# The RMS norms of a two-block transformer kernel: a row of scales by column, or two columns spread by TensorE

## Chip, cores and metric

One NeuronCore of a Trainium2 chip runs the whole program; the other cores are idle. The metric is device time in microseconds (us) of that core, from the first to the last instruction of one execution.

## What is computed

Two transformer blocks run in a row on 256 tokens of width 1024, in float32. The first block has sparse attention, a dense feed-forward part, a second attention (three branches, with a shared key/value projection `kv`), and a mixture of 8 experts; the second takes a context of 256 more tokens, has an mLSTM and a Fourier mixer, and a mixture of 16 experts. What matters here is the normalisation that stands ahead of nearly every part:

```
def rmsnorm(x, g):
    xf = x.astype(F32)
    y = xf * lax.rsqrt(jnp.mean(xf * xf, axis=-1, keepdims=True) + RMS_EPS)
    return (y * g.astype(F32)).astype(x.dtype)

def modulate(u, shift, scale):
    return u * (1.0 + scale[:, None, :]) + shift[:, None, :]
```

The mean goes over the 1024 channels of a token: each token has one scale. The gains and shifts go by channel.

## The kernel before

The activations are held transposed: `hT`, `uT`, `sq`, `yT`, `ctxT` are 128 partitions x 8 blocks x 256 tokens, channels in partitions, tokens along the row. The engines' programs are written out by hand, one function per engine, and every order is that of the code; semaphores tie them. TensorE's results go in turn to five PSUM banks (`open_job` on TensorE, `next_job` on the taker), banks 0 and 4 to 7 are used by hand in attention and feed-forward. SP streams the weights through six slots of 2 MB in a fixed order, each load waiting until the slot's former weights are used up.

A norm is in three programs. ScalarE (`norm`, L1290 to L1299) squares the 8 blocks in 4 instructions, waits for TensorE and takes a square root. TensorE (`norm`, L493 to L500) multiplies the squares by a matrix of ones, which gives the mean in all 128 partitions at once: 8 matmuls of 256 columns, which the trace shows as 16 records. VectorE (`norm`, L1603 to L1608) takes the reciprocal of the 128x256 root and scales the 8 blocks (`scaled`, L1601: block x gain column x scale row); ScalarE adds the shift (`shift`, L1312), block by block, and the projections on TensorE start block by block behind that.

```
mm = pe.matmul(b[:, 0:T], ones[:], sq[:, k, :], ...)                     # TensorE, L499
act.activation(root[:], b[:, 0:T], ACT.Sqrt, bias=epsc[:, 0:1])          # ScalarE, L1299
V(dve.reciprocal(rstd[:], root[:]))                                      # VectorE, L1606
```

There are nine such norms. In the order of the program: norm 0 ahead of the first attention (while the first weights land), norm 1 ahead of the dense feed-forward part, norm 2 ahead of the `kv` projection, norm 3 ahead of the router of the first mixture, norm 4 (final gain of block one, L2080 to L2084), the context norm (TensorE L1096, ScalarE L1503 and L1505, VectorE L2092), norm 5 ahead of block two, norm 6 of the mixer's output `yT` (`norm_residual`, L2213 to L2223), and norm 7 ahead of the second router. Behind norm 3 TensorE's program has `ada2_columns` (L489): 48 transposes of 2x128 rows of the second block's modulation, and then the router (L694). After the last mixture the kernel has one more norm that already works by token in two columns (L1278, L1575, L2251); the change leaves it alone.

ScalarE's functions live in tables; a load (`ACT_TABLE_LOAD`) stands ahead of an instruction whose function isn't in the current one.

Of the kernel before, what the change touches and what calls it, by code (L numbers as in the profile page):

```python
# [74 lines left out]
def program(nc, A, out):  # L75
    with ExitStack() as ctx:
# [3 lines left out]
        def sem(name):  # L80
            return ctx.enter_context(nc.semaphore(name))
# [145 lines left out]
        s_hT = sem("h_ready")  # L227
        s_ang = sem("angles_ready"); s_trig = sem("trig_ready")
        s_sq = sem("squares_ready"); s_shift = sem("blocks_shifted"); s_norm = sem("normed"); s_part = sem("blocks_scaled")
        s_sqc = sem("context_squares"); s_normc = sem("context_normed")  # L230
        s_rope = sem("roped")
        s_relused = sem("relu_used")
# [142 lines left out]
        def b3(ap, a):  # L375
            return ap.rearrange("p (a n) -> p a n", a=a)
# [48 lines left out]
            return mods[:, 112:208].rearrange("p (a w) -> p a w", w=2)[:, KT * i:KT * i + KT, which]  # L425

        ctx_sq = ar(6160, 2048).rearrange("p (k n) -> p k n", k=KT)
        root_c, rstd_c = trig[:, 0, :], trig[:, 1, :]

        def acc0(c):  # L430
            return ar(8192 + 512 * (c - FIRST) if c < 7 else 10240 + 512 * (c - 7), 512)
# [16 lines left out]
        def _(pe):  # L448
# [44 lines left out]
            def norm():  # L493
                b, _ = open_job(pe, "ms", "A")
                norm.n += 1
                for k in range(KT):
                    if k % 2 == 0:
                        pe.wait_ge(s_sq, 4 * norm.n - 3 + k // 2)
                    mm = pe.matmul(b[:, 0:T], ones[:], sq[:, k, :], start=(k == 0), stop=(k == KT - 1))  # L499
                mm.then_inc(res, 1)  # L500
            norm.n = 0

            def shifted(base, k):

# [396 lines left out]
            for j in range(4):  # L901
                mm = pe.transpose(b[:, P * j:P * j + P], tmp[:, 0, P * j:P * j + P], ident)
            mm.then_inc(res, 1)

            def index_scores(i0, i1):

# [52 lines left out]
            for n in range(2):  # L959
                w = chunk(f"wout.{n}")  # L960
                for i in range(2):
# [3 lines left out]
                    if 2 * n + i:  # L965
                        c = 6 + 2 * n + i
                        column_sums(c + 1 - FIRST, acc0(c), 4 * c)
            norm()

            settle()  # L970
            ffn(static_names("ffn", 6), 0, HALVES0, uT, 8)
# [28 lines left out]
                rows_to_columns(r, m)  # L1000
            pe.wait_ge(s_y, 1)
            norm()

            w = chunk("wkv.0")
            proj("raw", "A", w, 0, 2, uk, base=16)
# [64 lines left out]
            for n in range(2):  # L1070
# [2 lines left out]
                    proj("mix", "V", w, 256 * i, 2, oT)  # L1073
                frees(f"bout.{n}")
            norm()
            ada2_columns()
            router(uT, "router", E1, 32)
            routing(0, uT)
# [11 lines left out]
                    mm.then_inc(res, 1)  # L1090
            frees("ctx2")
            norm()
            b, _ = open_job(pe, "msc", "A")
            pe.wait_ge(s_sqc, 1)
            for k in range(KT):
                mm = pe.matmul(b[:, 0:T], ones[:], ctx_sq[:, k, :], start=(k == 0), stop=(k == KT - 1))  # L1096
            mm.then_inc(res, 1)
            norm()
            pe.wait_ge(s_normc, 1)
            w = chunk("win2.0")  # L1100
            for j in range(MH):
# [147 lines left out]
            for n in range(2):  # L1249
# [8 lines left out]
                    mm.then_inc(res, 1)  # L1258
                frees(f"out2.{n}")
            norm()  # L1260
            norm()
            router(uT, "router2", 20, 56)
            routing(1, uT)
            settle()
# [19 lines left out]
        def _(act):  # L1284
            def copy_job(label, dst, view):

                b = next_job(act, label, "A")
                act.activation(dst, view(b), ACT.Copy).then_inc(act_took, 1)  # L1288

            def norm(X, ready):  # L1290

                if norm.n:
                    act.wait_ge(s_norm, norm.n)
                norm.n += 1
                for i in range(4):
                    act.wait_ge(*ready(i))
                    act.activation(sq[:, 2 * i:2 * i + 2, :], X[:, 2 * i:2 * i + 2, :], ACT.Square).then_inc(s_sq, 1)
                b = next_job(act, "ms", "A")
                act.activation(root[:], b[:, 0:T], ACT.Sqrt, bias=epsc[:, 0:1]).then_inc(act_took, 1)  # L1299

            norm.n = 0

            def h_pairs(v):

                return lambda i: (s_hT, 4 * v - 3 + i)
# [128 lines left out]
            act.wait_ge(s_pack, 16)  # L1434
            co = OFF["c"][0]
            act.activation(cact[:], pack[:, co:co + 3 * KT], ACT.Silu).then_inc(s_cact, 1)
            norm(hT, h_pairs(1))
            copy_job("mrow", tmp[:, 0, :], lambda b: b)
            shift(uT, M(0), s_norm)
# [21 lines left out]
            raws(7)  # L1461
            copy_job("v", vt[:, 0], lambda b: b3(b, 2))
            attention("dsa")
            norm(hT, h_pairs(2))
            shift(uT, M(3), s_norm)
            silu(0, HALVES0)
            for r, m in rounds():
                act.wait_ge(s_rsum, r + 1)
                act.activation(sum_rows[r][0:32 * m, :], psum[0:32 * m, 1 + r % 3, :], ACT.Copy).then_inc(s_rcopy, 1)
            norm(hT, h_pairs(3))  # L1470
            shift(uk, M(12))
            shift(uT, M(6), s_norm)
# [17 lines left out]
            b = next_job(act, "gates", "A")  # L1490
            act.activation(gates[:], b[:, 0:96].rearrange("p (t n) -> p t n", t=2), ACT.Sigmoid).then_inc(act_took, 1)
            attention("nsa")
            norm(hT, h_pairs(4))
            shift(uT, M(9), s_norm)
            act.dma_start(sincos[:], A["sincos"][:, :, :]).then_inc(s_sc, 16)
# [2 lines left out]
            routing(0)  # L1498
            act.wait_ge(s_tab, 1)
            first_mixture()  # L1500
            norm(hT, h_pairs(5))
            act.wait_ge(s_ctxT, 1)
            act.activation(ctx_sq, ctxT, ACT.Square).then_inc(s_sqc, 1)  # L1503
            b = next_job(act, "msc", "A")
            act.activation(root_c, b[:, 0:T], ACT.Sqrt, bias=epsc[:, 0:1]).then_inc(act_took, 1)  # L1505
            norm(hT, h_pairs(6))
            shift(ctxT, M2(0, 1), s_normc)
            shift(uT, M2(0, 0), s_norm)
# [45 lines left out]
            act.activation(cols[:, 0:8], cols[:, 0:8], ACT.Sqrt, bias=epsc[:, 0:1]).then_inc(s_std, 1)  # L1554
            for i in range(2):
                copy_job("fT", uf[:, 2 * i:2 * i + 2, :], lambda b: b3(b, 2))
            for i in range(4):
                copy_job("y", yT[:, 2 * i:2 * i + 2, :], lambda b: b3(b, 2))
            norm(yT, lambda i: mark["y"][i])
# [20 lines left out]
        def _(dve):  # L1580
# [17 lines left out]
            def scaled(dst, X, g, r):  # L1598

                for k in range(KT):  # L1600
                    stt(dst[:, k, :], X[:, k, :], g[:, k:k + 1], r, ALU.mult, ALU.mult).then_inc(s_part, 1)  # L1601

            def norm(n, X, outs):  # L1603

                dve.wait_ge(*mark["ms"][n])
                V(dve.reciprocal(rstd[:], root[:]))  # L1606
                for dst, g in outs:
                    scaled(dst, X, g, rstd[:])  # L1608
                count[s_norm] = count.get(s_norm, 0) + 1

            def mods_from(n, chunks, src0, w, bias, rep):
# [24 lines left out]
            def G(i):  # L1636
                return gsc[:, KT * i:KT * i + KT]
# [439 lines left out]
                    b = next_job(dve, "xT", "V")  # L2077
                    V(dve.tensor_copy(ctxT[:, 4 * g:4 * g + 4, P * t:P * t + P], b3(b, 4)), dve_took)
            dve.sem_inc(s_ctxT, 1)
            dve.wait_ge(*mark["ms"][4])  # L2080
            V(dve.reciprocal(rstd[:], root[:]))
            for k in range(KT):
                ins = stt(uT[:, k, :], hT[:, k, :], pk("final_gain")[:, k:k + 1], rstd[:], ALU.mult, ALU.mult)
            N(ins, s_norm)  # L2084

            dve.wait_ge(s_norm, 5)
# [1 line left out]
            for i in range(4):  # L2088
                V(tt(hT[:, 2 * i:2 * i + 2, :], uT[:, 2 * i:2 * i + 2, :], sincos[:, 2 * i:2 * i + 2, :], ALU.add))
                dve.sem_inc(s_hT, 1)  # L2090
            dve.wait_ge(*mark["msc"][0])
            V(dve.reciprocal(rstd_c, root_c))  # L2092
            scaled(ctxT, ctxT, G(6), rstd_c)
            norm(5, hT, [(uT, G(5))])
            V(dve.memset(xm[:], 0.0), s_pad)

# [115 lines left out]

            def norm_residual(n, X, g):  # L2213

                dve.wait_ge(*mark["ms"][n])
                V(dve.reciprocal(rstd[:], root[:]))
                V(tt(xn[:], X[:], bc(rstd[:], KT), ALU.mult))
                for k in range(KT):
                    ins = stt(hT[:, k, :], xn[:, k, :], g[:, k:k + 1], hT[:, k, :], ALU.mult, ALU.add)
                    if k % 2:  # L2220
                        V(ins)
                        dve.sem_inc(s_hT, 1)
                dve.sem_inc(s_norm, 1)  # L2223
# [254 lines left out]
```

## Time and profile before

| | |
|---|---|
| median of 3 runs | 2227.4 us (2223.37 to 2228.73) |
| the profiled execution | 2224.47 us; its span 2222.4 us |
| TensorE matmul busy | 2059.5 us, 93% of the span |
| VectorE, ScalarE busy | 596.2 us (27%), 406.1 us (18%) |
| granted TensorE clock | mean 0.966 |
| weights and other data read | 638.68 MB, 288 GB/s over the span |

The profile gives, of one execution, what each engine did when. PE is TensorE, PEld its weight loads (which overlap), DVE VectorE, ACT ScalarE; L499 is line 499 of the kernel. PEclk is the clock that TensorE was granted, 1.00 for 2.4 GHz and 0.50 for 1.2 GHz. The chain of waits goes back from the last instruction, at each step to what released it; what lies on it sets the end.

### The profile page before, as it was taken

The page shows a single profiled execution, that of the slowest core. Times are in us where ns is not written, and L with a number is a line of the kernel's source. Part 1 is how long each engine was busy: PE and PEld are TensorE (multiplying, and loading weights), DVE is VectorE, ACT ScalarE, POOL GpSimd, SP SyncE. Part 2 cuts the span into 40 slices and gives each one's busy share as a digit, 9 for nine tenths or more (in the row PEclk, how much of TensorE's full clock was granted, in tenths as well). Part 3 has the DMA queues.
Part 4 walks back from the last instruction along what each step waited for, and adds up shares of the span by engine and source line. Part 5 has one row for each costly group of instructions (what it writes and reads, how often), then busy time and mean ns, then how long its engine had stood idle before and what let it go on. Part 6 is the DMA issues. An engine that isn't in the chain of part 4 may idle for free.

```text
span 2222.4 us, 75430 instructions
## 1 busy us (share of the span) xinstructions
PE 2059.5 (93%) x34412; PEld 1795.4 (81%) x34412; DVE 596.2 (27%) x1360; ACT 406.1 (18%) x812; POOL 11.9 (1%) x20
## 2 busy tenths in 40 slices
PE   5977999999999999999999999999997987899998
PEld 3766888878647899999898989898986776787776
DVE  2577543341442201010101010101006252322222
ACT  2142000020453201111111111111113422211111
POOL 0000000000010000000000000000000000000000
PEclk8999999989889799999999999999999998899999
DMA  9725988643475499999999999999991200499996
GB/s 326 263 99 194 345 306 325 227 146 119 171 257 198 177 393 333 395 350 384 395 386 395 389 394 391 394 391 394 393 393 39 76 26 13 184 400 409 411 404 251
DMA packets 253306, 640.83 MB, mean 288 GB/s; under 512 B 15152, under 2 KB 21424, under 8 KB 247984
## 3 DMA queue, kind: packets, MB, share of 16 engines
q1 hardware_dynamic: 252384, 634.93, 76.0%
q10 hardware_dynamic: 848, 4.84, 0.6%
q8 instruction: 54, 0.88, 0.2%
q14 instruction: 20, 0.16, 0.0%
HBM read 638.68 MB, written 1.05 MB: 288 GB/s over the span
## 4 chain that ended last, share of the span: by engine, by line
PE 70%; DMA 20%; DVE 5%; ACT 2%; SPq 2%; issue 1%; DVEq 0%; POOLq 0%; POOL 0%; ACTq 0%
PE psum L757 23%; DMA ring<-in_moe_w_up 13%; PE psum L515 8%; DMA ring<-in_w_up 5%; PE psum L657 4%; PE psum L642 3%; PE psum L666 3%; PE psum L860 3%; PE psum L737 2%; SPq L2302 2%; PE psum L851 2%; PE psum L874 1%; PE psum L475 1%; PE psum L810 1%; PE psum L1256 1%; PE psum L1107 1%
## 5 line engine op out<-in xcount | busy, mean ns | idle before, releaser
L757 PE MATMUL psum<-uT,ring 128*64 128x80 f32 (+1 forms) x14336 | 563.6, 237 | 23.6 <-DMA ring<-in_moe_w_up 21.5
L757 PEld LDWEIGHTS psum<-uT,ring 128*64 128x64 f32 x14336 | 532.3, 137 | 53.0 <-DMA ring<-in_moe_w_up 37.0
L757 PE MATMUL psum<-arena,ring 128*64 128x80 f32 (+1 forms) x7168 | 269.7, 236 | 0.2 <-issue 0.2
L757 PEld LDWEIGHTS psum<-arena,ring 128*64 128x64 f32 x7168 | 264.1, 137 | 0.3 <-issue 0.3
L1780 DVE TENSOR_TENSOR arena<-arena,psum 128x288 f32<-128x288 f32 x56 | 25.5, 454 | 729.1 <-PE psum L757 729.1
L1407 ACT ACTIVATE arena<-psum 128x384 f32<-128x384 f32 x56 | 27.5, 492 | 696.6 <-PE psum L757 696.6
L1626 DVE SCALAR_TENSOR_TENSOR arena<-ring,cact,arena 128x512 f32<-128x512 f32 x168 | 126.2, 751 | 5.7
L515 PE MATMUL psum<-uT,ring 128*128 128x256 f32 (+1 forms) x496 | 114.1, 391 | 3.9 <-ACT uT L1312 3.6
L515 PEld LDWEIGHTS psum<-uT,ring 128*128 128x128 f32 (+1 forms) x496 | 95.7, 195 | 22.1 <-issue 7.8
L515 PE MATMUL psum<-arena,ring 128*128 128x256 f32 x384 | 86.2, 386 | 4.9 <-ACT arena L1312 3.6
L657 PE MATMUL psum<-uT,ring 128*128 128x256 f32 x352 | 79.7, 386 | 9.8 <-DMA ring<-in_ffn_w_gate 9.8
L515 PEld LDWEIGHTS psum<-arena,ring 128*128 128x128 f32 x384 | 73.7, 193 | 16.0 <-issue 3.9
L851 PEld LDWEIGHTS psum<-uT,ring 128*64 128x64 f32 x2432 | 73.9, 138 | 13.1 <-issue 12.3
L657 PEld LDWEIGHTS psum<-uT,ring 128*128 128x128 f32 x352 | 68.2, 194 | 19.7 <-issue 10.1
L860 PE MATMUL psum<-uT,ring 128*64 128x64 f32 x2432 | 74.9, 223 | 6.1 <-DMA ring<-in_w_up 6.1
L860 PEld LDWEIGHTS psum<-uT,ring 128*64 128x64 f32 x2432 | 72.5, 138 | 7.5 <-DMA ring<-in_w_up 7.5
L666 PE MATMUL psum<-uT,ring 128*128 128x256 f32 x352 | 77.8, 379 | 0.0
L642 PE MATMUL psum<-arena,ring 128*128 128x256 f32 x352 | 77.6, 379 | 0.0
L851 PE MATMUL psum<-uT,ring 128*64 128x64 f32 x2432 | 74.4, 222 | 1.6 <-DMA ring<-in_w_gate 0.8
L1288 ACT ACTIVATE arena<-psum 128x512 f32<-128x512 f32 (+2 forms) x61 | 33.7, 552 | 226.6 <-PE psum L515 111.9
L642 PEld LDWEIGHTS psum<-arena,ring 128*128 128x128 f32 x352 | 66.9, 190 | 9.1
L666 PEld LDWEIGHTS psum<-uT,ring 128*128 128x128 f32 x352 | 66.9, 190 | 9.1
(420 smaller groups left out, 2048.6 us busy)
## 6 DMA issues: line engine op xcount, KB each, us to landing
ring<-in_moe_w_gate SPq DMA_DIRECT2D x224, 512.0 KB, 11.0
ring<-in_moe_w_up SPq DMA_DIRECT2D x224, 512.0 KB, 9.8
ring<-in_moe_w_down SPq DMA_DIRECT2D x224, 512.0 KB, 11.1
ring<-in_w_ada SPq DMA_DIRECT2D x36, 2048.0 KB, 14.2
ring<-in_w_up SPq DMA_DIRECT2D x19, 2048.0 KB, 11.2
ring<-in_w_down SPq DMA_DIRECT2D x19, 2048.0 KB, 9.8
ring<-in_w_gate SPq DMA_DIRECT2D x19, 2048.0 KB, 10.5
ring<-in_ffn_w_gate SPq DMA_DIRECT2D x5, 2048.0 KB, 7.9
```

The costliest lines, as they stand in the source:

```text
L515: mm = pe.matmul(b[0:rows, T * j:T * j + T], wt[:, k, c0 + P * j:c0 + P * j + rows], X[:, k, :], start=(k == 0), stop=(k == kt - 1))
L642: mm = pe.matmul(psum[:, 4 + j // 2, T * (j % 2):T * (j % 2) + T], down.w[:, 2 * (h % 2) + f, P * j:P * j + P], hid[:, h % 2, f, :], start ...
L657: mm = pe.matmul(psum[:, h % 2, T * f:T * f + T], ffn.g[:, k, 256 * (h % 2) + P * f:256 * (h % 2) + P * f + P], X[:, k, :], start=(k == 0) ...
L666: mm = pe.matmul(psum[:, 2 + h % 2, T * f:T * f + T], ffn.u[:, k, 256 * (h % 2) + P * f:256 * (h % 2) + P * f + P], X[:, k, :], start=(k = ...
L737: mm = pe.matmul(psum[HD * hc:HD * hc + HD, k // 4, N * (k % 4):N * (k % 4) + N], by_token[:, t, P * k + HD * hc:P * k + HD * hc + HD], M. ...
L757: mm = pe.matmul(out(HD * hc), w[:, c0 + HD * hc:c0 + HD * hc + HD], x, skip_group_check=True, **kw)
L851: mm = pe.matmul(psum[HD * hc:HD * hc + HD, 0, N * f:N * f + N], w[:, k, o:o + HD], M.xg[:, k, :], start=(k == 0), stop=(k == KT - 1), ski ...
L860: mm = pe.matmul(psum[HD * hc:HD * hc + HD, 1, N * f:N * f + N], w[:, k, o:o + HD], M.xg[:, k, :], start=(k == 0), stop=(k == KT - 1), ski ...
L1288: act.activation(dst, view(b), ACT.Copy).then_inc(act_took, 1)
L1407: act.activation(M.silu[:, 0, :], psum[:, 0, 0:4 * N], ACT.Silu).then_inc(M.sg, 1)
L1626: V(stt(acc, w[:, k, :], cact[:, k:k + 1], acc, ALU.mult, ALU.add), s_acc if k == KT - 1 else None)
L2302: sp.dma_start(dst, w.rearrange("e (k p) n -> p (e k) n", p=P)).then_inc(M.land[i], 16)
```

## The change

The sums are now taken with the squares as the stationary operand and one column of ones as the moving one: 16 matmuls of 128x1 per norm, into two columns of 128 partitions (token in partition). Root and reciprocal go over 128x2. Then TensorE spreads the two columns back to a row: a column, broadcast to 128x128, times the identity, once for each half of the tokens, into PSUM bank 6 (bank 7 for the context). VectorE's scaling reads that bank. The same is done in all nine norms. ScalarE gets a one-element square root ahead of six of the norms (0 to 4 and 6), so that the table is loaded there.

```diff
@@ TensorE
                 for k in range(KT):
                     if k % 2 == 0:
                         pe.wait_ge(s_sq, 4 * norm.n - 3 + k // 2)
-                    mm = pe.matmul(b[:, 0:T], ones[:], sq[:, k, :], start=(k == 0), stop=(k == KT - 1))
+                    for t in range(NT):
+                        mm = pe.matmul(b[:, t:t + 1], sq[:, k, P * t:P * t + P], ones[:, 0:1], start=(k == 0 and t == 0),
+                                       stop=(k == KT - 1), skip_group_check=True)
                 mm.then_inc(res, 1)
...
+            def spread(by_token, bank):
+
+                spread.n += 1
+                pe.wait_ge(s_rstd, spread.n)
+                for t in range(NT):
+                    mm = pe.matmul(psum[:, bank, P * t:P * t + P], by_token[:, t:t + 1].to_broadcast([P, P]), ident,
+                                   start=True, stop=True)
+                mm.then_inc(s_spread, 1)
...
             norm()
+            spread(rstd_t, 6)
             ada2_columns()
             router(uT, "router", E1, 32)
@@ ScalarE
+            def load_root_table():
+
+                act.activation(cols[:, 87:88], epsc[:, 0:1], ACT.Sqrt)
...
-                act.activation(root[:], b[:, 0:T], ACT.Sqrt, bias=epsc[:, 0:1]).then_inc(act_took, 1)
+                act.activation(root_t, b[:, 0:NT], ACT.Sqrt, bias=epsc[:, 0:1]).then_inc(act_took, 1)
@@ VectorE
+            def token_scales(ready, root, scales, bank):
+
+                dve.wait_ge(*ready)
+                V(dve.reciprocal(scales, root), s_rstd)
+                dve.wait_ge(s_spread, count[s_rstd])
+                return psum[:, bank, 0:T]
+
             def norm(n, X, outs):
 
-                dve.wait_ge(*mark["ms"][n])
-                V(dve.reciprocal(rstd[:], root[:]))
+                r = token_scales(mark["ms"][n], root_t, rstd_t, 6)
                 for dst, g in outs:
-                    scaled(dst, X, g, rstd[:])
+                    scaled(dst, X, g, r)
```

TensorE's order around norm 3, before (L515 is the output projection ahead of it, L499 the sums, L489 `ada2_columns`, L694 the router, L706 the transposes behind it):

```order
216 L515 MATMUL psum<-arena,ring 128x256 x64
217 L499 MATMUL psum<-sq,onesk 128x256 x8
218 L489 MATMUL psum<-pack,tmp 128x2 x8
...
226 L489 MATMUL psum<-pack,trig 128x2 x4
227 L694 MATMUL psum<-pack,uT 128x8 x16
228 L706 MATMUL psum<-pack,uT 128x128 x16
```

And now (L529 is that projection, L502 the sums, L512 the spread, L491 `ada2_columns`, L708 the router):

```order
219 L529 MATMUL psum<-arena,ring 128x256 x64
220 L502 MATMUL psum<-onesk,sq 128x1 x16
221 L512 MATMUL psum<-pack,cols 128x128 x2
222 L491 MATMUL psum<-pack,tmp 128x2 x8
...
230 L491 MATMUL psum<-pack,trig 128x2 x4
231 L708 MATMUL psum<-pack,uT 128x8 x16
232 L720 MATMUL psum<-pack,uT 128x128 x16
```

The 48 transposes followed the sums at once; they now stand behind the spread, which waits for VectorE's reciprocal.

TensorE's order at norm 4, the context norm and norm 5, before (L1089 transposes the context, L499 and L1096 are the sums, L1107 is the first projection of block two):

```order
281 L1089 MATMUL psum<-pack,ring 128x128 x16
282 L499 MATMUL psum<-sq,onesk 128x256 x8
283 L1096 MATMUL psum<-arena,onesk 128x256 x8
284 L499 MATMUL psum<-sq,onesk 128x256 x8
285 L1107 MATMUL psum<-uT,ring 128x256 x8
```

And now:

```order
285 L1107 MATMUL psum<-pack,ring 128x128 x16
286 L502 MATMUL psum<-onesk,sq 128x1 x16
287 L512 MATMUL psum<-pack,cols 128x128 x2
288 L1116 MATMUL psum<-onesk,arena 128x1 x16
289 L512 MATMUL psum<-pack,cols 128x128 x2
290 L502 MATMUL psum<-onesk,sq 128x1 x16
291 L512 MATMUL psum<-pack,cols 128x128 x2
292 L1130 MATMUL psum<-uT,ring 128x256 x8
```

Three rows of 256-column sums became three rows of single-column sums, each with a spread that waits for VectorE behind it, ahead of the next sums.

## Rows read from the trace of the kernel before

**Rows 1.** The page's chain of waits: shares of the span by engine.

```profile
PE 70%; DMA 20%; DVE 5%; ACT 2%; SPq 2%; issue 1%; DVEq 0%; POOLq 0%; POOL 0%; ACTq 0%
```

**Rows 2.** The chain in order of time, at norm 2: start, length, what.

```profile
455.98 5.44 PE psum L499 x16
...
462.01 1.76 DVE rstd L1606
...
464.97 1.10 PE psum L515 x4
```

**Rows 3.** The timeline at the kernel's last norm: start, length, engine, line.

```profile
2212.96 3.63 PE L1278 MATMUL psum<-onesk,sq 128*128 128x1 f32 x32
2216.63 0.26 ACT L1575 ACTIVATE cols<-psum,epsc 128x2 f32<-128x2 f32 x1 [3.06 <-PE psum L1278]
2216.92 0.17 DVE L2251 RECIPROCAL cols<-cols 128x2 f32<-128x2 f32 x1 [4.51 <-ACT cols L1575]
```

**Rows 4.** The chain in order of time, at norm 0.

```profile
42.41 0.65 PE psum L902 x4
...
43.69 1.76 DVE rstd L1606
```

**Rows 5.** The timeline at norm 1.

```profile
199.65 0.48 DVE L1661 SCALAR_TENSOR_TENSOR hT<-psum,mods,hT 128x256 f32<-128x256 f32 x1 [0.30 <-PE psum L515]
...
201.39 1.28 ACT L1299 ACT_TABLE_LOAD   x1
203.59 0.47 ACT L1299 ACTIVATE root<-psum,epsc 128x256 f32<-128x256 f32 x1 [0.92 <-PE psum L499]
...
205.96 0.48 DVE L1601 SCALAR_TENSOR_TENSOR uT<-hT,gsc,rstd 128x256 f32<-128x256 f32 x1
```

**Rows 6.** The chain in order of time, behind norm 1.

```profile
199.99 13.10 DMA ring<-in_ffn_w_gate
```

**Rows 7.** Stretches: us, busy PE, PEld, DVE, ACT, POOL, then PEclk, DMA share, GB/s.

```profile
450.00:456.00 6.00, 6.00 (x27) 5.37 (x25) 1.22 (x3) 3.95 (x6) 0.00 (x0) 0.50 1.10 353
456.00:459.50 3.50, 3.50 (x9) 2.78 (x10) 1.23 (x7) 0.00 (x0) 0.00 (x0) 0.50 1.05 384
459.50:461.50 2.00, 1.90 (x9) 1.34 (x7) 0.00 (x0) 0.06 (x1) 0.00 (x0) 0.99 0.83 304
...
717.40:720.00 2.60, 2.60 (x49) 2.57 (x48) 2.00 (x2) 0.47 (x1) 0.00 (x0) 1.00 1.05 404
...
722.50:727.50 5.00, 5.00 (x24) 5.00 (x25) 2.02 (x13) 2.36 (x4) 0.00 (x0) 0.50 0.58 197
...
2213.00:2216.60 3.60, 3.59 (x34) 3.50 (x32) 0.00 (x0) 0.56 (x1) 0.00 (x0) 1.00 0.02 5
```

**Rows 8.** The chain in order of time, at norm 3.

```profile
713.97 3.47 PE psum L499 x16
...
722.43 5.29 PE psum L694 x24
727.72 3.51 PE psum L706 x16
```

**Rows 9.** The chain in order of time, from the context norm to norm 5.

```profile
1680.61 5.39 PE psum L1096 x16
...
1686.40 0.63 ACT sq L1297
...
1687.16 3.71 PE psum L499 x16
...
1691.37 3.19 ACT arena L1312 x8
...
1695.32 2.05 PE psum L1107 x4
```

**Rows 10.** The chain in order of time, at norms 6 and 7.

```profile
1859.23 3.71 PE psum L499 x16
...
1872.52 5.45 PE psum L499 x16
```

More of the change, by code:

```diff
@@ L229, in program @@
         s_sq = sem("squares_ready"); s_shift = sem("blocks_shifted"); s_norm = sem("normed"); s_part = sem("blocks_scaled")
+        s_rstd = sem("scales_by_token"); s_spread = sem("scales_spread")
         s_sqc = sem("context_squares"); s_normc = sem("context_normed")
@@ L427, in program @@
         ctx_sq = ar(6160, 2048).rearrange("p (k n) -> p k n", k=KT)
-        root_c, rstd_c = trig[:, 0, :], trig[:, 1, :]
+        root_t, rstd_t = cols[:, 92:94], cols[:, 94:96]
+        root_c, rstd_c = cols[:, 80:82], cols[:, 82:84]
         def acc0(c):
@@ L498, in norm @@
                         pe.wait_ge(s_sq, 4 * norm.n - 3 + k // 2)
-                    mm = pe.matmul(b[:, 0:T], ones[:], sq[:, k, :], start=(k == 0), stop=(k == KT - 1))
+                    for t in range(NT):
+                        mm = pe.matmul(b[:, t:t + 1], sq[:, k, P * t:P * t + P], ones[:, 0:1], start=(k == 0 and t == 0),
+                                       stop=(k == KT - 1), skip_group_check=True)
                 mm.then_inc(res, 1)
             norm.n = 0
+            def spread(by_token, bank):
[5 more added lines that the diff above has]
+                mm.then_inc(s_spread, 1)
+            spread.n = 0
             def shifted(base, k):
@@ L968, in _ @@
             norm()
+            spread(rstd_t, 6)
             settle()
@@ L1002, in _ @@
             norm()
+            spread(rstd_t, 6)
             w = chunk("wkv.0")
@@ L1075, in _ @@
             norm()
+            spread(rstd_t, 6)
             ada2_columns()
@@ L1092, in _ @@
             norm()
+            spread(rstd_t, 6)
             b, _ = open_job(pe, "msc", "A")
@@ L1095, in _ @@
             for k in range(KT):
-                mm = pe.matmul(b[:, 0:T], ones[:], ctx_sq[:, k, :], start=(k == 0), stop=(k == KT - 1))
+                for t in range(NT):
+                    mm = pe.matmul(b[:, t:t + 1], ctx_sq[:, k, P * t:P * t + P], ones[:, 0:1], start=(k == 0 and t == 0),
+                                   stop=(k == KT - 1), skip_group_check=True)
             mm.then_inc(res, 1)
+            spread(rstd_c, 7)
             norm()
+            spread(rstd_t, 6)
             pe.wait_ge(s_normc, 1)
@@ L1260, in _ @@
             norm()
+            spread(rstd_t, 6)
             norm()
+            spread(rstd_t, 6)
             router(uT, "router2", 20, 56)
@@ L1436, in _ @@
             act.activation(cact[:], pack[:, co:co + 3 * KT], ACT.Silu).then_inc(s_cact, 1)
+            act.wait_ge(consts, 1)
+            load_root_table()
             norm(hT, h_pairs(1))
@@ L1463, in _ @@
             attention("dsa")
+            load_root_table()
             norm(hT, h_pairs(2))
@@ L1469, in _ @@
                 act.activation(sum_rows[r][0:32 * m, :], psum[0:32 * m, 1 + r % 3, :], ACT.Copy).then_inc(s_rcopy, 1)
+            load_root_table()
             norm(hT, h_pairs(3))
@@ L1492, in _ @@
             attention("nsa")
+            load_root_table()
             norm(hT, h_pairs(4))
@@ L1500, in _ @@
             first_mixture()
+            load_root_table()
             norm(hT, h_pairs(5))
@@ L1504, in _ @@
             b = next_job(act, "msc", "A")
-            act.activation(root_c, b[:, 0:T], ACT.Sqrt, bias=epsc[:, 0:1]).then_inc(act_took, 1)
+            act.activation(root_c, b[:, 0:NT], ACT.Sqrt, bias=epsc[:, 0:1]).then_inc(act_took, 1)
             norm(hT, h_pairs(6))
@@ L1556, in _ @@
                 copy_job("fT", uf[:, 2 * i:2 * i + 2, :], lambda b: b3(b, 2))
+            load_root_table()
             for i in range(4):
@@ L2079, in _ @@
             dve.sem_inc(s_ctxT, 1)
-            dve.wait_ge(*mark["ms"][4])
-            V(dve.reciprocal(rstd[:], root[:]))
+            r = token_scales(mark["ms"][4], root_t, rstd_t, 6)
             for k in range(KT):
-                ins = stt(uT[:, k, :], hT[:, k, :], pk("final_gain")[:, k:k + 1], rstd[:], ALU.mult, ALU.mult)
+                ins = stt(uT[:, k, :], hT[:, k, :], pk("final_gain")[:, k:k + 1], r, ALU.mult, ALU.mult)
             N(ins, s_norm)
@@ L2090, in _ @@
                 dve.sem_inc(s_hT, 1)
-            dve.wait_ge(*mark["msc"][0])
-            V(dve.reciprocal(rstd_c, root_c))
-            scaled(ctxT, ctxT, G(6), rstd_c)
+            scaled(ctxT, ctxT, G(6), token_scales(mark["msc"][0], root_c, rstd_c, 7))
             norm(5, hT, [(uT, G(5))])
@@ L2213, in norm_residual @@
             def norm_residual(n, X, g):
-                dve.wait_ge(*mark["ms"][n])
-                V(dve.reciprocal(rstd[:], root[:]))
-                V(tt(xn[:], X[:], bc(rstd[:], KT), ALU.mult))
+                r = token_scales(mark["ms"][n], root_t, rstd_t, 6)
+                V(tt(xn[:], X[:], bc(r, KT), ALU.mult))
                 for k in range(KT):
```

## The prediction

> **What bounds the kernel.** I read the chain of waits first, because it says which engine sets the end: 70% of it is TensorE, 20% DMA, and 5% VectorE [rows 1]. Nine norms on the path of a kernel of 2224 us can only matter through the few microseconds in which TensorE has nothing else, so I then followed the chain in order of time through each of them. Norm 2 is typical [rows 2]: sums 5.44 us, then root, reciprocal of 1.76, first scaled block, first shift, and the projection starts 3.5 us after the sums ended. The reader should see that root plus reciprocal are only 2.2 us of that, and that the sums are as long as everything behind them. Next, how fast TensorE runs there, from the table of stretches [rows 7]: its granted clock has two levels, 1.00 (2.4 GHz) and 0.50 (1.2 GHz). From 450 to 456 it did nearly only matmuls of 4 and 2 columns, at 0.50. The sums of 256 columns began at 456, still at 0.50, and 3.5 us later the grant was 1.00. So the wide sums do two things, and the second is not in the code: they form the mean, and the grant rose while they ran.
>
> **Parts that shrink.** The change's new forms already stand in the trace, at the kernel's last norm [rows 3]: root of 128x2 0.26 us against 0.47 for 128x256 [rows 5], reciprocal 0.17 against 1.75 [rows 2, 4]. That saves 0.21 + 1.58 = 1.8 us per norm where both are on the path.
>
> **Parts that are added.** The spread is two matmuls of 128x128, four records. Four transposes of the same size took 0.65 us at 1.00 [rows 4]; with the hand-overs to TensorE and back I take 0.7. At 0.50 the sixteen of L706 took 3.51, 0.22 each [rows 8]: four of them, 0.9, and the 0.2 of pipeline that remains of 0.65 after four of 0.11, give 1.15 with hand-overs. Net, root to scaling: 1.1 us gained at 1.00, 0.65 at 0.50. VectorE's scaling now reads PSUM; an instruction of that form with a PSUM operand took 0.48, like the scaling from SBUF [rows 5], so nothing is added; at most a few hundredths for each of the 72 blocks, 1 to 2 us in all, which I keep for the upper end.
>
> **The sums.** At 1.00, thirty-two single-column records took 3.63 us [rows 3], sixteen of 256 columns 3.47 to 3.71 [rows 8, 10]: no difference, because each record now waits for its own 128-column weight load. At 0.50, twenty-four records of 8 columns took 5.29, 0.22 each [rows 8], so thirty-two take 7.1. The Trainium skill (TensorE: Matmul & The Clock Gate, "Back-to-back issue gap") lets a matmul of up to 64 columns start about every 25 ns; by that alone the sums would shrink to 0.8 us. The row says 0.11 each, so the sum goes by the row.
>
> What matters is the level. The narrow matmuls in these rows never saw it rise: 450 to 456 at 0.50, the router of 8 columns 722.5 to 727.5 at 0.50 [rows 7]. Single-column sums behind wide work stayed at 1.00 for their 3.6 us at the very end of the kernel [rows 7], so a level already high isn't lost at once. I therefore take: a norm that starts at 0.50 stays there through its sums and its spread; one that starts at 1.00 has its sums mostly at 1.00 and its spread at 0.50.
>
> **Norm by norm**, against the profiled execution:
> - Norm 0: sums and root hide behind the first weights; the reciprocal at 43.69 is on the path [rows 4]. 1.58 less, spread 0.7 more: -0.9.
> - Norm 1: TensorE then waits for a weight load issued at 199.99 that lands at 213.1 [rows 6], far behind the scaling at 206 [rows 5]. 0, either way.
> - Norm 2: starts at 0.50. Sums 7.1 for 5.44 [rows 2], +1.65; less 0.65: +1.0. If the level rose as before: -1.1.
> - Norm 3: sums 3.5 at 1.00, half a microsecond more if the level drops under them. Then order counts. The 48 short transposes filled the wait for the reciprocal, 2.6 us at 1.00 [rows 7]. Now they stand behind the spread: root, reciprocal, hand-overs 0.5, spread 0.9, transposes 2.6 at 1.00 or 5.2 at 0.50 if their weight loads double as the others do, router 32 x 0.22 = 7.05. From the end of the sums at 717.4: 717.4 + 0.5 (sums) + 0.5 + 0.9 + 5.2 + 7.05 = 731.6, where the router ended at 727.7 [rows 8]: +3.9. With all up to the router at 1.00: 717.4 + 0.5 + 0.45 + 2.6 + 7.05 = 728.0, +0.3. I take +3.5, near the upper end, since nothing in that stretch is wide.
> - Norms 4, context, 5, chained through three engines in order. The context's sums start when ScalarE has squared the context, 1680.5; at 0.50 they end at 1687.6. Root and reciprocal 0.5, the spread 0.9 on TensorE ahead of norm 5's sums: these run 1689.0 to 1696.1 (before 1687.16 to 1690.87 [rows 9]). ScalarE's root 0.3 stands ahead of the 3.2 us of context shifts, then the first shift of `uT` with its hand-overs, 0.7: the first projection at 1700.3, before 1695.3 [rows 9]. +5.0. All at 1.00: norm 5's squares begin at 1686.4 [rows 9], a quarter of a microsecond earlier with a shorter root, so -0.3. I take +4.5, since the sums of norm 4 may leave the level high for a moment.
> - Norm 6: starts at 1.00 [rows 10], 3.71 us; the sums may lose up to 1 us, the rest gains 0.65 to 1.1: 0. Whole at 0.50: +2.9.
> - Norm 7: starts at 0.50, 5.45 [rows 10]. +1.65 - 0.65 = +1.0. If the level rose as before: -1.1.
> - Table loads: the load at 201.39 ended at 202.67, the root waited for TensorE until 203.59 [rows 5]; so in all five that stand ahead of a root. Loading early is worth 0, and the load's cover (ScalarE waiting for `hT`) is there too. The Trainium skill (ScalarE: Activation LUTs, "What ACT_TABLE_LOAD costs") counts 2.66 us for each switch, with a drain. By that, the root at 203.59 came 2.2 us after the load began and could not have started yet; the trace shows no drain behind the load.
>
> Sum: -0.9 + 0 + 1.0 + 3.5 + 4.5 + 0 + 1.0 = **+9.1 us**. Nothing downstream absorbs it: weights of both mixtures are released by TensorE's own progress, so DMA waits move with it. 2224.5 becomes 2233.6. The median of the runs lies 2.9 above the profiled execution: 2236.5.
>
> **Rivals.**
> *The level holds up (ends not slower).* The single-column sums raise or keep the level as the wide ones do, and the shorter pauses of TensorE save some of the slow starts behind norms. For: the last norm's sums at 1.00 [rows 7]. Against: two long narrow stretches at 0.50. Lower ends of the list: -0.9 - 1.1 + 0.3 - 0.3 - 1.1 - 1.1 = -4.2, 2223.2; with three slow starts of about 3 us spared, 1.5 us each, -8.7, 2218.7. It decides where sums that begin at 0.50 end in less than 6 us. Chance 0.15.
> *The order is cheap.* The transposes of `ada2_columns` don't slow down, and half of the sums find the level high: norm 3 +0.3 to +1, context and norm 5 +2.5: about +4.5, 2232. Chance 0.23.
> *Everything slow.* Norm 3 at +5, norm 6 at +2.9, PSUM reads dearer by 1: about +14, 2241.5. Chance 0.15.
> *Weight loads hide under single-column matmuls*, as the 25 ns would have it. Each norm's sums would end 2.8 us earlier; with the squares of the last pair as the limit, 1 to 2 us for seven norms, about -12, 2215.5. The row of 3.63 us speaks against it. The Trainium skill's rule above is this one. Chance 0.02.
> *The change doesn't do what it says* holds for the table part only, worth 0 above.
>
> **How the numbers follow.** Forecast 0.45. A measurement can tell about 0.3% from no change, 6.7 us. Slower by more: forecast 0.45 less a tail of 0.03, all slow 0.15, and 0.03 of the cheap order: 0.60. Faster by more: the weight-load rival 0.02 and the better half of the first, 0.06: 0.08. The rest, 0.32, within. The range goes from 2225 (most of the first rival left out) to 2243 (all slow, plus 1.5 by which the median of three runs moved).
>
> **What would show it.** Right: in the profile after, the sums that begin at 0.50 (norms 2, 5 and 7, the context's) take near 7 us, with the grant at 0.50 throughout; the 48 transposes end near 724, and the router near 731; the first projection of block two starts 4 to 5 us later after norm 4's sums than before; the chain at norm 2 shows root 0.26, reciprocal 0.17, spread near 1.1. Wrong: those sums end in 5.5 us or less, or the grant rises inside them; or the mean grant of the whole run is not below 0.966.

## The result, and the profile after

| | before | after |
|---|---|---|
| median, 22 runs of each | 2227.85 us (2223.22 to 2232.08) | 2233.98 us (2227.19 to 2242.82) |
| ratio | | 1.0026, interval 1.0015 to 1.0037 |
| the profiled execution | 2224.47 us, span 2222.4 | 2233.69 us, span 2231.9 |
| granted TensorE clock, mean | 0.966 | 0.957 |

The change makes the kernel slower, by 6 us, near the 0.3% from which a difference counts. Measured again on another chip (below) it was 1.0033, 1.0016 to 1.0051. The span of the profiled execution moved by 9.5 us. The page's head after:

```profile
span 2231.9 us, 75805 instructions
...
PE 2079.8 (93%) x34592; PEld 1822.7 (82%) x34592; DVE 581.7 (26%) x1360; ACT 404.7 (18%) x818; POOL 11.8 (1%) x20
...
PEclk9988999989899899999999999999997997899999
```

VectorE is busy 14.5 us less, as the short reciprocals promise, and TensorE 20 us more, for the same number of tokens. The chain in order of time (start, length, what) at norm 2, which [rows 2] show before:

```profile
453.43 6.93 PE psum L502 x32
...
460.38 0.27 ACT cols L1328
...
460.75 0.18 DVE cols L1642
...
460.96 1.24 PE psum L512 x4
...
463.47 0.77 PE psum L529
```

Root, reciprocal and spread together end 1.8 us after the sums, the projection starts 3.1 us after them (3.5 before). But the sums take 6.93 us, where 256 columns took 5.44. At norm 3 (before: [rows 8]):

```profile
714.28 3.48 PE psum L502 x32
...
718.30 0.71 PE psum L512 x4
719.01 3.88 PE psum L491 x48
722.89 6.93 PE psum L708 x32
```

The sums at the high level take 3.48 us, as before (3.47). The router ends 15.5 us after the sums began, where it was 13.75. From norm 4 to the first projection of block two (before: [rows 9]):

```profile
1672.39 3.43 PE psum L1107 x16
1675.81 3.77 PE psum L502 x32
...
1681.81 6.97 PE psum L1116 x32
...
1689.32 1.22 PE psum L512 x4
1690.55 6.63 PE psum L502 x32
...
1701.42 2.90 PE psum L1130 x6
```

29.0 us, where before 24.25 lay between 1671.07 and 1695.32. And at norms 6 and 7 (before: [rows 10]):

```profile
1866.42 3.72 PE psum L502 x32
...
1879.27 6.97 PE psum L502 x32
...
1889.28 7.00 PE psum L708 x32
```

Why 3.5 in one place and 7 in another, of the same 32 records? The table of stretches (us, then busy PE, PEld, DVE, ACT, POOL, then the granted clock, DMA share, GB/s), after:

```profile
42.00:62.00 20.00, 17.07 (x78) 13.99 (x79) 4.43 (x12) 7.00 (x13) 0.00 (x0) 1.00 0.98 352
453.40:460.40 7.00, 6.95 (x33) 6.86 (x32) 1.23 (x7) 0.02 (x1) 0.00 (x0) 0.50 0.77 281
...
714.30:717.80 3.50, 3.45 (x31) 3.36 (x31) 0.97 (x2) 0.65 (x2) 0.00 (x0) 1.00 0.70 196
718.30:719.00 0.70, 0.70 (x5) 0.58 (x6) 0.00 (x0) 0.00 (x0) 0.00 (x0) 1.00 1.05 410
719.00:722.90 3.90, 3.90 (x50) 3.88 (x49) 3.65 (x12) 3.26 (x8) 0.00 (x0) 0.59 0.65 240
...
1675.80:1679.00 3.20, 3.20 (x31) 3.20 (x30) 0.90 (x2) 0.00 (x0) 0.00 (x0) 0.98 0.00 0
1679.00:1701.40 22.40, 17.82 (x79) 17.01 (x80) 12.07 (x29) 8.47 (x18) 0.00 (x0) 0.50 0.00 0
```

And the stretch from norm 4 to the first projection of block two, and 30 us around norm 7, before:

```profile
1671.00:1695.30 24.30, 16.16 (x64) 13.42 (x65) 18.63 (x31) 10.97 (x20) 0.00 (x0) 0.86 0.06 21
1872.00:1902.00 30.00, 21.16 (x90) 18.39 (x90) 11.77 (x48) 12.84 (x24) 0.00 (x0) 0.67 0.00 1
```

and both after:

```profile
1672.30:1701.40 29.10, 24.43 (x124) 23.63 (x125) 14.84 (x33) 9.08 (x19) 0.00 (x0) 0.56 0.05 20
1872.00:1902.00 30.00, 19.51 (x88) 18.78 (x88) 13.69 (x43) 7.51 (x17) 0.00 (x0) 0.52 0.00 1
```

From 453.4 to 460.4 TensorE is busy 6.95 of 7.0 us, with single-column matmuls and their weight loads, and the grant stays at 0.50 (1.2 GHz) to the end; under the 256 columns of before it rose after 3.5 us [rows 7]. Over the whole stretch from norm 4 to block two the mean grant is 0.56, where it was 0.86; and from 1679 to 1701.4, with TensorE busy 17.8 of 22.4 us, it is 0.50 throughout. The Trainium skill (TensorE: Matmul & The Clock Gate, Part 1) says that "the default state is throttled, and activity releases the throttle". In these rows a TensorE that the profile shows busy was not granted 1.00, so for busy time as the profile counts it they do not bear that sentence out.

Where the 9.5 us of the two profiled executions lie, from starts in the two chains: norm 0 -0.75, norm 2 +1.05, norm 3 +1.8, norms 4 to 5 +4.8, norm 6 -0.45, norm 7 +1.05, together +7.5; outside the norms +2.0. That last is itself a sum of both signs: ahead of norm 0 +0.35, from there to the weights' DMA -2.3, the wait for it +0.15, norm 2 to norm 3 +1.8, norm 3 to norm 4 -0.8, block two to norm 6 +1.1, behind the start of the second router +1.7. Most of the -2.3 lies in the projections behind norm 0, which took 14.05 us for 64 records instead of 15.67, with the grant at 1.00 (first row above) instead of a mean of 0.89.

### The profile page after: what moved, and what is told of

The parts are those of the page before. It is cut to its first block, busy times and chain, and to the rows that moved or that the text cites. A ratio compares the mean times of both kernels' runs of the same rounds, so it can differ in the third digit from the quotient of the medians.

```text
span 2231.9 us, 75805 instructions
## 1 busy us (share of the span) xinstructions
PE 2079.8 (93%) x34592; PEld 1822.7 (82%) x34592; DVE 581.7 (26%) x1360; ACT 404.7 (18%) x818; POOL 11.8 (1%) x20
## 3 DMA queue, kind: packets, MB, share of 16 engines
HBM read 638.68 MB, written 1.05 MB: 287 GB/s over the span
## 4 chain that ended last, share of the span: by engine, by line
PE 70%; DMA 21%; DVE 4%; SPq 2%; ACT 2%; issue 1%; DVEq 0%; POOLq 0%; POOL 0%; ACTq 0%
PE psum L771 23%; DMA ring<-in_moe_w_up 13%; PE psum L529 8%; DMA ring<-in_w_up 6%; PE psum L671 3%; PE psum L656 3%; PE psum L680 3%; PE psum L874 3%; PE psum L751 2%; SPq L2340 2%; PE psum L502 1%; PE psum L1130 1%; PE psum L1279 1%; PE psum L539 1%; PE psum L824 1%; PE psum L477 1%
## 5 line engine op out<-in xcount | busy, mean ns | idle before, releaser
L529 PE MATMUL psum<-uT,ring 128*128 128x256 f32 (+1 forms) x496 | 109.8, 381 | 1.6 <-ACT uT L1341 1.3
L529 PEld LDWEIGHTS psum<-uT,ring 128*128 128x128 f32 (+1 forms) x496 | 92.6, 188 | 18.6 <-issue 5.5
L529 PE MATMUL psum<-arena,ring 128*128 128x256 f32 x384 | 88.0, 391 | 2.7 <-ACT arena L1380 1.4
L529 PEld LDWEIGHTS psum<-arena,ring 128*128 128x128 f32 x384 | 75.0, 196 | 14.1 <-ACT arena L1380 1.8
```

Of the source, the lines that this page charges most:

```text
L529: mm = pe.matmul(b[0:rows, T * j:T * j + T], wt[:, k, c0 + P * j:c0 + P * j + rows], X[:, k, :], start=(k == 0), stop=(k == kt - 1))
```

## Experiments

The theory after the result: what the sums cost is TensorE's level, which does not rise under single-column sums and rose under wide ones. Rivals: that the new order at norm 3 (48 transposes behind the spread) costs the time; that the early table loads matter; that TensorE's path through three chained norms costs it by its spreads. Ratios are to the kernel before, run on the same chip.

| kernel | median, us | ratio | interval |
|---|---|---|---|
| wide sums by token, all norms | 2222.2 | 0.9977 | 0.9966 to 0.9987 |
| the same, second and third time | 2222.8, 2220.0 | 0.9973, 0.9964 | 0.9959 to 0.9987, 0.9950 to 0.9978 |
| the change, spread behind the transposes | 2239.5 | 1.0046 | 1.0024 to 1.0068 |
| before, with early table loads | 2229.1 | 1.0012 | 0.9999 to 1.0024 |
| the change in norms 4, context, 5 only | 2233.0 | 1.0029 | 1.0016 to 1.0042 |
| the change in norms 0 to 3, 6, 7 only | 2230.1 | 1.0020 | 0.9999 to 1.0041 |
| wide sums, norm 3 as before, two times | 2217.6, 2219.6 | 0.9954, 0.9970 | 0.9938 to 0.9970, 0.9956 to 0.9984 |
| wide sums, norms 3, 4, context, 5 as before | 2219.1 | 0.9961 | 0.9945 to 0.9978 |
| wide sums, spread behind the transposes | 2222.8 | 0.9974 | 0.9960 to 0.9989 |
| the change, again | 2234.0 | 1.0033 | 1.0016 to 1.0051 |

### Wide sums: 128 columns of ones instead of one

```diff
-mm = pe.matmul(b[:, t:t + 1], sq[:, k, P * t:P * t + P], ones[:, 0:1], ...)
+mm = pe.matmul(b[:, P * t:P * t + P], sq[:, k, P * t:P * t + P], ones[:], ...)
...
-act.activation(root_t, b[:, 0:NT], ACT.Sqrt, ...)
+act.activation(root_t, b[:, 0:T:P], ACT.Sqrt, ...)
```

The context norm is edited in the same way. Nothing else differs: the same weights are loaded in as many records, root, reciprocal and spread are those of the change, and 127 of the 128 columns that come out are never read. (More columns moved are also more columns written to PSUM; no run tells the two apart.)

> The changed kernel, with 128 columns of ones as the moving operand of the sums in place of one column (same records, same weight loads; the root reads one column of each half). Theory A, the cost is the TensorE clock, which stays at 0.50 under single-column sums: the grant rises inside the sums of norms 2, 5 and 7 and of the context norm; they take 4.5 to 5.7 us in place of 6.6 to 7.0, and the kernel lands 5 to 7 us below the changed one, near 2228. Theory B, the cost is the doubled number of weight loads and the longer row of dependent steps whatever the clock: the sums stay near 7 us and the time near 2234.

It stood below the kernel before all three times, and 14.0 us below the change on the chip where both ran. The first measurement, 2222.2, is also 6 us below the 2228 of theory A, which had the grant right and the gain too small. Norm 7's sums, which the expectation put at 4.5 to 5.7 us, took 6.2, 6.3 and 5.9 in the three traces. Of the third execution, the chain at norm 2:

```profile
452.16 5.41 PE psum L502 x32
...
458.18 0.72 PE psum L512 x4
...
460.17 0.89 PE psum L529 x3
```

and the stretches:

```profile
452.20:455.50 3.30, 3.30 (x17) 3.30 (x18) 1.22 (x7) 1.34 (x3) 0.00 (x0) 0.54 1.10 353
455.50:457.60 2.10, 2.06 (x17) 1.87 (x15) 0.00 (x0) 0.00 (x1) 0.00 (x0) 0.92 1.06 387
...
1664.40:1688.20 23.80, 16.57 (x124) 15.67 (x125) 15.36 (x35) 9.09 (x19) 0.00 (x0) 0.93 0.06 21
```

The grant is 0.50 for most of the first 3.3 us of the sums and 1.00 at their end, and they take 5.4 us instead of 6.9; the spread behind them then runs at 1.00, 0.72 instead of 1.24; the projection starts 8.0 us after the sums' start (10.0 after, 9.0 before). From norm 4 to block two 23.8 us at a mean grant of 0.93, against 29.0, with the same three spreads in the chain: it isn't the spreads as such that cost the time there. The group of the sums' matmuls, first in the change, then here:

```profile
L502 PE MATMUL psum<-onesk,sq x256: 167/343/372, 16.8 to 1885.9; 128*128 128x1 f32 x128
```

```profile
L502 PE MATMUL psum<-onesk,sq x256: 272/275/553, 16.8 to 1870.2; 128*128 128x128 f32 x128
```

(count, then shortest, median and longest in ns.) At the high level a record of 128 columns is longer than the shortest of one column, 272 against 167 ns, but the stream isn't: 32 of either take near 3.5 us at 1.00, about 0.11 us each, and the weight loads, one to a record, fill that time (PEld is busy 3.36 of 3.50 us in the row at 714.3 above). That the loads set the pace is read from these rows; no run changed them alone.

### The order at norm 3

```diff
             norm()
-            spread(rstd_t, 6)
             ada2_columns()
+            spread(rstd_t, 6)
             router(uT, "router", E1, 32)
```

> The changed kernel, with the spread of norm 3 behind the 48 short transposes of ada2_columns on TensorE, as the sums were before. If those transposes ahead of the router are what norm 3 lost: router's end 2 us earlier against the end of the sums (12.0 us after it in the changed kernel, 10.3 before), time 2 us lower. If the spread, now late, costs what the transposes save (they end about 720.5, spread 1.2, first scaled and shifted block 1.1, so the router starts near 722.9 as it does now): 0.

Not faster: neither the 2 us less nor the 0 that was expected. Whether it is slower than the change is not shown, since its interval, from five runs only, overlaps both of the change's. Its chain at norm 3:

```profile
707.39 3.46 PE psum L502 x32
710.86 3.88 PE psum L491 x48
714.74 1.17 PE psum L512 x4
...
717.17 6.97 PE psum L708 x32
```

16.75 us to the router's end, 15.5 in the first execution of the change, where the grant fell at the same place (in the second, below, it fell earlier, and norm 3 took 17.7). The transposes take 3.88 in both, for the grant falls under them in both (means 0.58 and 0.59); but the spread, which stood ahead of the fall and took 0.71, now stands behind it and takes 1.17, and 1.3 us from its end to the router, the first scaled block, are no longer covered. That the transposes hide root and reciprocal, 0.5 us, is worth less than this.

The same move with wide sums:

> Wide sums by token in all norms, and at norm 3 the spread behind the 48 transposes of ada2_columns instead of ahead of them. With single-column sums this order cost about 1.2 us at norm 3 (16.75 against 15.53), since the spread then ran at 0.50. With the grant at 1.00 through transposes and spread, the transposes cover root and reciprocal (0.5 us), and nothing is paid for it: norm 3 near 13.9 us where the wide sums with the spread ahead took 14.4. So 0.5 us below the run with wide sums everywhere if the grant holds to the spread; 0.5 to 1 above it if the grant falls before the spread.

Median 2222.8, beside 2222.8 of the wide sums with the spread ahead: no difference that a run tells. Norm 3 by its trace took 15.0 us, not 13.9:

```profile
709.20 3.57 PE psum L502 x32
712.77 2.63 PE psum L491 x48
715.40 0.65 PE psum L512 x4
...
716.15 0.49 DVE uT L1637
...
716.67 0.52 ACT uT L1341
...
717.32 6.92 PE psum L708 x32
```

The grant held to the spread, and still the router began 8.1 us after the sums' start, where it began after 7.5 in all three traces of the wide sums with the spread ahead: 0.65 us lost by the order. The rest of the distance to 13.9 (the second of those traces) is the router itself, 6.92 us against 6.45; in the first it took 6.92 too, and norm 3 14.4. What the expectation left out: ahead of the transposes, the spread lets them run beside the first scaled and shifted block, 1.3 us of VectorE, ScalarE and hand-overs with the pipeline's end; behind them, that block stands bare. The transposes can cover the roots (0.5 us) or the first scaling and shift (1.3), and these are longer.

### The table loads alone

```diff
+            def load_root_table():
+                act.activation(cols[:, 87:88], epsc[:, 0:1], ACT.Sqrt)
```

The kernel before with this function, its six calls and, ahead of the first, a wait for the constants; everything else unchanged.

> The kernel before, with only the one-element square root that loads the root table early, at the same six places. All theories of the prediction: 0 within 1 us, since each load ended before TensorE's sums did. If a drain of about 1.4 us behind a load were real: norms 1 and 3 would start scaling up to 1 us earlier and the time fall by about 1.

The interval includes 1, and leaves no room for a gain over 0.01%. Loading the tables early is worth nothing here, as forecast.

### Which norms carry it

The change in a part of the norms, by a set that the three engines ask; the others keep the sums, root and reciprocal of before:

```diff
+BY_TOKEN = {4, "c", 5}          # the other half: {0, 1, 2, 3, 6, 7}
...
+if norm.n - 1 not in BY_TOKEN:
+    mm = pe.matmul(b[:, 0:T], ones[:], sq[:, k, :], start=(k == 0), stop=(k == KT - 1))
+    continue
```

> Norms 4, 5 and the context norm as in the changed kernel, the other six as before (all with the table loaded early). By my account of the trace these three carry half of the loss: from norm 4's first sums to the first projection of block two 5 us longer than before (25.6 against 20.7), time 2232 to 2233. If the loss were spread evenly over the norms: a third of 6 us, 2230.

Norms 4, context and 5 alone give 1.0029, as much as the whole change. In the trace their stretch is that of the change: 1670.84 to 1699.86, 29.0 us, 4.8 more than before; the 6.7 us between the medians is above that, but its interval goes from 3.6 to 9.4.

> The complement of the run with norms 4, context and 5 alone: norms 0, 1, 2, 3, 6 and 7 by token with single-column sums, norms 4, context and 5 with the sums and roots of the kernel before. By the traces of before and after, norm by norm (norm 0 0.75 less, norm 2 1.05 more, norm 3 1.8 more, norm 6 0.44 less, norm 7 1.07 more): 2.7 us more than the kernel before, about 0.1%. If the losses add (theory: each norm's own time on the path counts in full), this run at +2.7 and the three alone at +4.8 stand beside +7.5 for all. Rival: the three carry the whole loss and the terms of the others are given back between the norms: 0 or less. A difference of over 5 us would speak against both.

1.0020, with an interval from 0.9999 to 1.0041: this holds the +2.7 us expected (1.0012), and holds 0 only at its edge. The two halves' ratios add to 1.005, more than the whole change showed in either of its measurements; the intervals are wide enough for 1.004, and whether the losses add is left open by these two runs.

### Is the row form better anywhere?

```diff
+BY_TOKEN = {0, 1, 2, 4, "c", 5, 6, 7}      # wide sums in these, norm 3 as before
```

> Sums by token with a moving operand of 128 columns in all norms but norm 3, which has the row form of the kernel before. Norm 3 took 13.75 us from the start of its sums to the end of the router's matmuls in the kernel before, and 14.4 in the run with wide sums everywhere. If that norm's own time counts in full: 0.65 us below the run with wide sums everywhere, some 4.5 to 5 us below the kernel before. If the wait for the long reciprocal, beside which the 48 transposes ran, is worth nothing: the same as with wide sums everywhere, within 0.3 us.

> The wide sums by token in all norms once more, beside the two variants on one chip. Before, it ran 0.23% below the kernel before (0.13 to 0.34%). If that was the chip and not the kernel, the interval now includes 1; if the grant is what the width buys, it stands at 0.9966 to 0.9987 again, with the sums that begin at 0.50 at 5.3 to 6.2 us in the trace.

5 us apart where 0.65 was expected. But in these two executions norm 3 itself differs by 0.1 us, and the stretch from the dense feed-forward part to norm 2, in which both kernels issue the same work, by 2.6 us (240.0 against 242.6). So the distance was put to the test before it was believed, with a third kernel beside it, and the change on the same chip:

```diff
+BY_TOKEN = {0, 1, 2, 6, 7}                 # norms 3, 4, context and 5 as before
```

> Wide sums by token everywhere but at norm 3, once more. Its first run was 0.46% below the kernel before (0.30 to 0.62%), 5 us below the wide sums everywhere beside it, where the two traces differ by only 0.1 us at norm 3 itself (13.8 against 13.9 from the sums' start to the router's end) and by up to 2.7 us each in stretches that no norm touches (from the first expert to norm 2 240.0 against 242.6). Theory: the norms' own time is what the change can move, so the two kernels are within 1 us of each other and the first distance was chance; this run then stands at 0.9965 to 0.9980. Rival: the row form at norm 3 is worth 5 us by where the grant stands later; then 0.9940 to 0.9965 again.

> Wide sums by token in norms 0, 1, 2, 6 and 7; norms 3, 4, context and 5 as in the kernel before. From norm 4's sums to the first projection of block two the kernel before took about 20.7 us, the wide sums by token 21.2 and 21.5, so this kernel is 0.5 to 0.8 us below the one with norm 3 alone left as before, 0.9950 to 0.9975 of the kernel before. If it is above 0.9985, then the three norms' spread and short roots were worth more than their own time on the path shows.

> Wide sums by token in all norms, on the chip of the two variants and of the change itself. 0.9966 to 0.9987 of the kernel before, as twice before; and 7 to 11 us below the change with single-column sums, the one difference between the two being how many columns the sums move.

> The change itself, beside the wide sums on one chip. By its first measurement 1.0015 to 1.0037 of the kernel before; in the trace, norm 2 near 10.0 us from its sums' start to the projection (9.0 before, 8.0 with wide sums), and the sums that begin at 0.50 near 7 us again. If the loss were a matter of one chip, this run would be within 0.1% of the kernel before.

On that chip the three stand at 2219.6, 2219.1 and 2220.0: no difference that their intervals tell, some 3 us wide to either side. The first distance did not come back and is best taken for chance. Within that, it doesn't matter in norms 3 to 5 whether scales come by row or by token, as long as the sums are wide. The change stands 14.0 us above the wide sums (2234.0 against 2220.0), which differ from it in the moved columns alone; 7 to 11 were expected. The norm 3 of this last execution of the change:

```profile
714.29 4.57 PE psum L502 x32
...
719.40 1.22 PE psum L512 x4
720.62 4.41 PE psum L491 x48
725.03 6.93 PE psum L708 x32
```

17.7 us, 2.1 more than in the first: here the grant fell inside the sums (a mean of 0.73 over them), and spread and transposes ran at 0.50.

### What lies outside the norms

From the chains' starts, in us; the first column begins with the first matmul of the dense feed-forward part. Between the norms all these kernels issue the same work:

| execution | dense feed-forward part to norm 2's sums | norm 2 | to norm 3's sums | norm 3 to router's end | norm 4 to block two | span |
|---|---|---|---|---|---|---|
| before | 242.7 | 9.0 | 249.0 | 13.75 | 24.25 | 2222.4 |
| the change | 242.7 | 10.0 | 250.8 | 15.5 | 29.0 | 2231.9 |
| the change, again | 242.6 | 10.0 | 247.2 | 17.7 | 28.9 | 2236.6 |
| wide sums | 242.7 | 7.9 | 243.9 | 14.4 | 24.9 | 2226.5 |
| wide sums, third | 240.1 | 8.0 | 247.0 | 13.8 | 23.8 | 2214.9 |

One kernel, the same in both of its rows, differs by up to 3.6 us in stretches that no norm touches (the change, from norm 2 to norm 3: 250.8 at a mean grant of 0.92, 247.2 at 0.94), and at norm 3 by 2.1; norm 2 and norms 4 to 5 repeat within 1.1. Where they were followed up, these differences come with the grant. In the 240.1 the narrow matmuls ahead of norm 2 still ran at 1.00, and the last 24 records took 2.86 us; in the 242.7 the grant had a mean of 0.58, and they took 5.30. Of the third execution with wide sums, and of the kernel before:

```profile
448.00:452.00 4.00, 4.00 (x31) 3.13 (x31) 2.32 (x6) 2.62 (x6) 0.00 (x0) 1.00 1.10 349
```

```profile
448.00:456.00 8.00, 8.00 (x41) 6.48 (x37) 2.92 (x7) 4.55 (x7) 0.00 (x0) 0.58 1.10 351
```

## Why the prediction was right, and where it wasn't

The predicted time was 2236.5; 2234.0 was measured, twice, inside 2225 to 2243. The likeliest sign was slower, which it is, but by 6.1 and 7.0 us, on either side of the 6.7 from which the prediction called it slower: by the first measurement the outcome is the "within" that had 0.32, by the second the "slower" that had 0.60.

The mechanism held: single-column sums do not raise the level, sums that begin at 0.50 take 7 us, and all that follows them is paid at 0.50 too. Term by term, of the profiled executions:

| term | forecast | measured |
|---|---|---|
| norm 0 | -0.9 | -0.75 |
| norm 1, behind the weights' DMA | 0 | 0 |
| norm 2 | +1.0 | +1.05 |
| norm 3 | +3.5 | +1.8, and +3.9 in the second execution |
| norms 4, context, 5 | +4.5 | +4.8, +4.7 in the second |
| norm 6 | 0 | -0.45 |
| norm 7 | +1.0 | +1.05 |
| table loads | 0 | 0 (0.9999 to 1.0024 alone) |
| sum | +9.1 | +7.5 |
| outside the norms | 0 | +2.0 |
| median to median | +9.1 | +6.1 and +7.0 |

Norm 1's 0 is by the same wait as in [rows 6], now 13.23 us from 197.31, behind a spread that ended by 203.

Norm 2's +1.05 is itself two small errors that cancel: the sums cost 1.5 for a forecast of 1.65, and root to projection gained 0.45 for 0.65, as the spread took 1.24. Scaling from PSUM took 0.49 at norm 2, 0.50 from SBUF before, so the 1 to 2 us kept for it were not needed. Norm 6's small gain is no rule either: in the trace of the run with the spread behind the transposes its sums took 6.18 us at a mean grant of 0.57, and the norm lost 2.0.

**The step that was mis-sized** is norm 3: "a norm that starts at 1.00 has its sums mostly at 1.00 and its spread at 0.50" was one of two cases. In the first execution the level lasted through sums and spread and fell under the transposes; in the second it fell inside the sums. The forecast of +3.5 took the second, near enough, and spread (0.7 or 1.2) and router (6.9) came out as worked. The "5.2" for the transposes at 0.50 was too high: they took 3.88 at a mean of 0.59, and 4.41 in the second execution, at 0.50 throughout. What that saved, the sums took there, 1.1 us longer than before where 0.5 was forecast.

**The step that failed** is the way from the profiled execution to the median. 2.9 us was added because the median before stood that much above its profiled execution. After, the profiled execution (2233.69) stands at the median (2233.98). A single trace has the level's accidents in it, several us either way, and so has its distance to the median. That is the whole of the 2.5 us by which the forecast was too high. The execution itself was forecast at 2233.6 and took 2233.7, though in part by compensation: the norms cost 1.6 less than forecast, the rest 2.0 more. So "nothing downstream absorbs it" is not borne out as a rule: what the two executions differ by outside the norms has both signs, and +2.0 is their sum. (In the rival *everything slow* the terms add to 14.5, 2241.9, not to "about +14".)

The rivals: *the level holds up* fell, for no single-column sums that began at 0.50 ended in under 6 us. *The order is cheap* fell at norms 4 to 5 (4.8 for 2.5). *Everything slow* fell at norm 6, which gained in both executions of the change (0.45 us in the first). *Weight loads hide under single-column matmuls* fell: 3.48 us for 32 records at 1.00. The Trainium skill's figure for the start of narrow matmuls (TensorE: Matmul & The Clock Gate, "Back-to-back issue gap"), about 25 ns, would have those sums end in 0.8 us, an estimate of 32 such starts; the measurement decides. The same section says that this figure leaves out the weight loads and that in streams of weight load and matmul both set the spacing, with which these rows agree.

What the prediction missed is that its own first rival had a cheap kernel behind it: the parts that shrink were worth nearly what it said (1.0 us at norm 2 with the spread at 1.00, for 1.1), and what stood against them was one slice in the moving operand.

## What to carry to other kernels

Where every matmul has its own weight load, as here, a narrower moving operand saved no time (3.5 us for 32 records at 1.00 either way), and TensorE's level was lost for what stood behind it. Try a wide moving operand, even if most of its result is thrown away, and look at the granted clock of the stretch before and behind each edit. In a kernel whose level changes often, compare two executions stage by stage before reading anything into their difference, and take a distance of a few us between two variants as real only when it comes back on another chip.

## What the runs showed that was not expected

Moving 128 columns instead of one, for the same two columns of results, made the whole kernel 14 us faster (2220.0 against 2234.0), and 4 to 7 us faster than the kernel before. A TensorE that the profile shows busy 6.95 of 7.0 us, with single-column matmuls and 128-column weight loads, was left at 0.50. Of the 7.0 us by which the wide sums stand below the kernel before, the norms' own stretches in the third trace show about 3.5 (norm 0 0.75, norm 2 1.0, norm 3 nothing, norms 4 to 5 0.4, norms 6 and 7 1.35); the others lie between the norms, where the level fell later, and whether this kernel brings that about or only met it is left open. The runs of the change also spread wider than those of before, 15.6 us against 8.9 over 22 each, which no experiment took up.
